# Banded attention: the rotary half swap done by transfers between partitions instead of by TensorE

### What does this kernel compute?

```python
def rope(x, pos):                      # x: rows, heads, 64
    ...
    return jnp.concatenate([x1 * cos - x2 * sin, x2 * cos + x1 * sin], axis=-1)

q = rope(P[..., :A_WIDTH].reshape(B, T, N_HEADS_A, HEAD_DIM), pos)
ka = rope(P[..., A_WIDTH:A_WIDTH + KV_WIDTH_A].reshape(B, T, N_KV_A, HEAD_DIM), pos)
attn = swa_banded(q, ka, va, sink)     # 64-row chunks, each sees itself and two before
```

### What was edited?

The two swap products of each tile leave TensorE's program, with their claims of banks 5 and 6. GpSimd issues four transfers per tile, one for each group of 32 partitions, from `R1` into one of two buffers `RU`, a tile ahead of its cosine product. The sign moves into the sine table. VectorE waits for the transfers, multiplies the buffer by the sine in place in one instruction where it had two out of PSUM, and adds as before. GpSimd's loop over the tiles is written out.

```diff
-    long[1] = np.tile(np.sin(ang), (4, 1))
+    long[1] = np.tile(np.concatenate([-np.sin(ang), np.sin(ang)]), (2, 1))
...
-    RU = TMP[:, 2, 0:768].rearrange("p (a t) -> p a t", t=P)
+    RU = [x.rearrange("p (a t) -> p a t", t=P) for x in (TMP[:, 2, 0:768], SIDE[:, 0:768])]
...
+            def swap_halves(m):
+                at, n = m * P, P if m < TILES else DEC_SEQ
+                for q in range(4):
+                    out, src = slice(q * 32, q * 32 + 32), slice((q ^ 1) * 32, (q ^ 1) * 32 + 32)
+                    e.dma_start(RU[m % 2][out, :, 0:n], R1[src, 0:6, at:at + n]).then_inc(S(f"swapped{m % 2}"), 16)
...
+            def rotary(m):
+                c0, n = m * P, P if m < TILES else DEC_SEQ
+                tok = slice(c0, c0 + n)
                 e.wait_ge(S("rt_free"), 1)
                 e.sem_inc(S("rt_free"), -1)
+                if m < TILES:
+                    swap_halves(m + 1)
                 e.tensor_tensor(RT[:, :, 0:n], R1[:, 0:6, tok], COS[:, tok].unsqueeze(1).broadcast_to([P, 6, n]), ALU.mult).then_inc(S("rt_ready"), 1)
...
-            rotary(P, 0)
-            rotary(P, P)
+            swap_halves(0)
+            rotary(0)
+            rotary(1)
...
-            with e.Fori(0, TILES - 2) as i:
-                store_att(P, i * P, beside=i * P + 2 * P)
+            for i in range(TILES - 2):
+                store_att(P, i * P, beside=i + 2)
...
-            def swapped(i, n):
-                tok = bass.ds(i, n)
-                claim(5, 6)
-                e.matmul(PS[:, 2560:2560 + 4 * n].rearrange("p (a t) -> p a t", a=4), perm, R1[:, 0:4, tok], start=True, stop=True)
-                e.matmul(PS[:, 3072:3072 + 2 * n].rearrange("p (a t) -> p a t", a=2), perm, R1[:, 4:6, tok], start=True, stop=True).then_inc(S("swap_psum"), 1)
...
-                e.wait_ge(S("swap_psum"), 1)
-                e.sem_inc(S("swap_psum"), -1)
-                e.tensor_tensor(RU[:, 0:4, 0:n], PS[:, 2560:2560 + 4 * n].rearrange("p (a t) -> p a t", a=4), sn, ALU.mult)
-                e.tensor_tensor(RU[:, 4:6, 0:n], PS[:, 3072:3072 + 2 * n].rearrange("p (a t) -> p a t", a=2), sn[:, 0:2, :], ALU.mult).then_inc(S("dve_done"), 1)
+                i, n, ru = m * P, P if m < TILES else DEC_SEQ, RU[m % 2]
+                e.wait_ge(S(f"swapped{m % 2}"), 64 * ((5, 4)[m % 2] * l + m // 2 + 1))
+                e.tensor_tensor(ru[:, :, 0:n], ru[:, :, 0:n], SIN[:, i:i + n].unsqueeze(1).broadcast_to([P, 6, n]), ALU.mult).then_inc(S("dve_done"), 1)
```

More of the change, by code:

```diff
@@ L146, in build @@
     raw_dram = nc.dram_tensor("raw_dram", [P, 3 * PAIRS, T], F32, kind="Internal").ap()
-    for_vector = {n + "_psum" for n in ("swap", "score", "cs", "up", "down")}
+    for_vector = {n + "_psum" for n in ("score", "cs", "up", "down")}
     sems = {}
@@ L620, in store_att @@
                 e.sem_inc(S("ot_ready"), -1)
-                move(mix_dram[:, 0:4, bass.ds(c0, n)], OT[:, :, 0:n])
+                move(mix_dram[:, 0:4, c0:c0 + n], OT[:, :, 0:n])
                 if beside is not None:
-                    rotary(n, beside)
+                    rotary(beside)
                 moved()
                 give(e, "ot_free")
-            def rotary(n, c0):
-                tok = bass.ds(c0, n)
+            def swap_halves(m):
[6 more added lines that the diff above has]
+                tok = slice(c0, c0 + n)
                 e.wait_ge(S("rt_free"), 1)
                 e.sem_inc(S("rt_free"), -1)
+                if m < TILES:
+                    swap_halves(m + 1)
                 e.tensor_tensor(RT[:, :, 0:n], R1[:, 0:6, tok], COS[:, tok].unsqueeze(1).broadcast_to([P, 6, n]), ALU.mult).then_inc(S("rt_ready"), 1)
@@ L643, in _ @@
             give(e, "cached_ready")
-            with e.Fori(0, TILES - 2) as i:
-                store_att(P, i * P, beside=i * P + 2 * P)
+            for i in range(TILES - 2):
+                store_att(P, i * P, beside=i + 2)
             store_att(P, SEQ - 2 * P)
-            rotary(DEC_SEQ, SEQ)
+            rotary(TILES)
             store_att(P, SEQ - P)
@@ L842, in _ @@
                 dense8(n % 2, 3 * (n % 2), "dense_psum")
-            e.wait_ge(S("heads_pe"), 1)
-            e.sem_inc(S("heads_pe"), -1)
-            def swapped(i, n):
-                tok = bass.ds(i, n)
-                claim(5, 6)
-                e.matmul(PS[:, 2560:2560 + 4 * n].rearrange("p (a t) -> p a t", a=4), perm, R1[:, 0:4, tok], start=True, stop=True)
-                e.matmul(PS[:, 3072:3072 + 2 * n].rearrange("p (a t) -> p a t", a=2), perm, R1[:, 4:6, tok], start=True, stop=True).then_inc(S("swap_psum"), 1)
             def scores(n, parts):
@@ L918, in tile @@
                 d = tile_groups(i)
-                swapped(i * P, P)
                 raw_group(d[0])
@@ L928, in tile @@
                 raw_group(d[3])
-            swapped(0, P)
             raw_group(0)
@@ L948, in _ @@
             cached = [(0, DEC_SEQ, 0), (1, P, DEC_SEQ)]
-            swapped(SEQ, DEC_SEQ)
             values(DEC_SEQ)
@@ L1607, in _ @@
                 if b == 5:
-                    give(e, "heads_pool", "heads_pe")
+                    give(e, "heads_pool")
                 if b == 0:
@@ L2396, in _, with rotary @@
             e.sem_inc(S("dve_done"), -1)
-            def rotary(i, n, slot):
-                sn = SIN[:, bass.ds(i, n)].unsqueeze(1).broadcast_to([P, 4, n])
-                e.wait_ge(S("swap_psum"), 1)
-                e.sem_inc(S("swap_psum"), -1)
-                e.tensor_tensor(RU[:, 0:4, 0:n], PS[:, 2560:2560 + 4 * n].rearrange("p (a t) -> p a t", a=4), sn, ALU.mult)
-                e.tensor_tensor(RU[:, 4:6, 0:n], PS[:, 3072:3072 + 2 * n].rearrange("p (a t) -> p a t", a=2), sn[:, 0:2, :], ALU.mult).then_inc(S("dve_done"), 1)
+            def rotary(m, slot):
+                i, n, ru = m * P, P if m < TILES else DEC_SEQ, RU[m % 2]
+                e.wait_ge(S(f"swapped{m % 2}"), 64 * ((5, 4)[m % 2] * l + m // 2 + 1))
+                e.tensor_tensor(ru[:, :, 0:n], ru[:, :, 0:n], SIN[:, i:i + n].unsqueeze(1).broadcast_to([P, 6, n]), ALU.mult).then_inc(S("dve_done"), 1)
                 e.wait_ge(S("dve_done"), 1)
                 e.sem_inc(S("dve_done"), -1)
-                give(e, "bank5", "bank6")
                 e.wait_ge(S("rt_ready"), 1)
                 e.sem_inc(S("rt_ready"), -1)
-                e.tensor_tensor(QR[:, :, 0:n], RT[:, 0:4, 0:n], RU[:, 0:4, 0:n], ALU.add)
-                e.tensor_tensor(KR[:, :, slot, 0:n], RT[:, 4:6, 0:n], RU[:, 4:6, 0:n], ALU.add).then_inc(S("dve_done"), 1)
+                e.tensor_tensor(QR[:, :, 0:n], RT[:, 0:4, 0:n], ru[:, 0:4, 0:n], ALU.add)
+                e.tensor_tensor(KR[:, :, slot, 0:n], RT[:, 4:6, 0:n], ru[:, 4:6, 0:n], ALU.add).then_inc(S("dve_done"), 1)
                 e.wait_ge(S("dve_done"), 1)
@@ L2484, in tile @@
                 normalised(1, P, 256)
-                rotary(i * P, P, i % 2)
+                rotary(i, i % 2)
                 raw_lows(range(d[0] - 1, d[1]))
@@ L2489, in tile @@
                 raw_lows(range(d[1], d[3]))
-            rotary(0, P, 0)
+            rotary(0, 0)
             masked(0, P, 256, CST[:, C_AE:C_AE + 256])
@@ L2501, in _ @@
             e.sem_inc(S("kc_ready"), -1)
-            rotary(SEQ, DEC_SEQ, 0)
+            rotary(TILES, 0)
             e.memset(r1flat[:, 0:r0].rearrange("p (a t) -> p a t", a=3)[:, :, 0:1], 0.0).then_inc(S("dve_done"), 1)
```

### What did one profiled run look like?

How to read it: one execution, slowest core, us unless ns; L and a number is a source line. 1 busy time by engine, 2 the same in 40 slices (tenths; PEclk the granted TensorE clock), 3 DMA queues, 4 the chain that set the end, 5 groups by cost and what they waited for, 6 DMA issues and landing times. The chain is left out here.

```text
span 3963.6 us, 84415 instructions
## 1 busy us (share of the span) xinstructions
PE 3560.1 (90%) x32662; PEld 3282.7 (83%) x32662; DVE 1767.5 (45%) x2693; ACT 1299.9 (33%) x2505; POOL 161.4 (4%) x186
## 2 busy tenths in 40 slices
PE   6999799968888999999889987998689799999996
PEld 5988477758878999999879875777588699999995
DVE  3254556534554343333442545554345633333334
ACT  3343545323552111111332444443235511111113
POOL 0010000000100000000200100000100000000002
PEclk8999789979999999999989987999799899999998
DMA  2222200117621111111121132001275211111111
GB/s 86 62 71 85 95 21 27 74 62 260 223 97 35 46 48 42 42 53 42 47 69 51 66 103 72 21 32 69 99 266 207 70 43 43 48 48 48 42 48 55
DMA packets 240704, 298.79 MB, mean 75 GB/s; under 512 B 26616, under 2 KB 195952, under 8 KB 239504
## 3 DMA queue, kind: packets, MB, share of 16 engines
q1 hardware_dynamic: 224656, 229.93, 18.3%
q0 software_dynamic: 15744, 64.65, 4.2%
HBM read 228.91 MB, written 65.63 MB: 74 GB/s over the span
## 5 line engine op out<-in xcount | busy, mean ns | idle before, releaser
L778 PE MATMUL PS<-HH,WH 128*128 128x352 f32 (+2 forms) x3584 | 1192.6, 333 | 64.6 <-PEq L762 64.0
L778 PE MATMUL PS<-HH,WL 128*128 128x352 f32 (+2 forms) x3584 | 1166.1, 325 | 0.0
L778 PE MATMUL PS<-HL,WH 128*128 128x352 f32 (+2 forms) x3584 | 1164.8, 325 | 0.0
L778 PEld LDWEIGHTS PS<-HH,WH 128*128 128x128 f32 x3584 | 686.5, 192 | 82.6 <-issue 78.7
L778 PEld LDWEIGHTS PS<-HH,WL 128*128 128x128 f32 x3584 | 686.4, 192 | 2.7 <-issue 0.3
L778 PEld LDWEIGHTS PS<-HL,WH 128*128 128x128 f32 x3584 | 684.3, 191 | 0.0
L2310 DVE TENSOR_TENSOR WL<-WRAW,WH 128x1024 fp32r<-128x1024 f32 x192 | 236.9, 1234 | 662.0 <-DVEq L2309 661.9
L1522 ACT CAST WH<-WRAW 128x1024 fp32r<-128x1024 f32 x216 | 226.4, 1049 | 656.1 <-ACTq L1531 608.5
L1492 PE MATMUL PS<-GH,WH 128*128 128x352 f32 x1056 | 340.1, 322 | 0.0
L1492 PE MATMUL PS<-GH,WL 128*128 128x352 f32 x1056 | 339.5, 322 | 0.0
L1492 PE MATMUL PS<-GL,WH 128*128 128x352 f32 x1056 | 339.5, 322 | 0.0
(11 more groups left out here) (329 smaller groups left out, 4869.7 us busy)
## 6 DMA issues: line engine op xcount, KB each, us to landing
WRAW<-in_w_gate_up SPq DMA_DIRECT2D x88, 512.0 KB, 3.7
W<-split_dram SPq DMA_DIRECT2D x48, 512.0 KB, 4.6
WRAW<-in_w_down SPq DMA_DIRECT2D x44, 512.0 KB, 3.5
WH<-split_dram SPq DMA_DIRECT2D x40, 512.0 KB, 3.7
WL<-split_dram SPq DMA_DIRECT2D x40, 512.0 KB, 4.6
WRAW<-in_w_in SPq DMA_DIRECT2D x38, 512.0 KB, 3.7
raw_dram<-MIX SPq DMA_DIRECT2D x24, 528.0 KB, 2.6
R<-raw_dram SPq DMA_DIRECT2D x24, 512.0 KB, 3.7
```

The lines of the kernel that those rows point to most:

```text
L778: ins = e.matmul(out, lhs(k, wp), rhs(k, xp), start=first, stop=(k == n - 1 and xp == 1))
```

### How fast was the old version?

| quantity | before |
|---|---|
| median of 3 runs | 3953.09 us (3944.21 to 3955.67) |
| span of the profiled execution | 3963.6 us |
| TensorE matmul busy (PE) | 3560.1 us, 90% |
| VectorE busy (DVE) | 1767.5 us, 45% |
| ScalarE busy (ACT) | 1299.9 us, 33% |
| GpSimd busy (POOL) | 161.4 us, 4% |
| mean granted TensorE clock | 0.934 |

### What was predicted before the run?

TensorE, nearly always at work, was taken to bound the attention: seven full tiles' swaps give 9.0 us per layer, the sample tile perhaps 0.4; two layers 19 us, less 4, leaves 15. Forecast 3938 us, range 3922 to 3958 us.

### What happened to the run time?

Faster: a run takes 0.72% less time than it did.

| quantity | after |
|---|---|
| median of 6 runs | 3932.18 us (3924.21 to 3940.52) |
| the kernel before, 6 runs beside it | 3955.85 us (3944.21 to 3967.59) |
| ratio, 95% interval | 0.9928, 0.991 to 0.9947 |
| profiled execution: span, own time | 3938.7 us, 3940.52 us |

The kernel became faster by 0.72% by the ratio; the medians differ by 23.7 us. In a second comparison, beside the experiments, seventeen more runs of the kernel before gave 3966.42 us (3951.91 to 3983.21) and four of the changed kernel 3935.70 us: ratio 0.992 (0.9906 to 0.9935).

What follows compares the result with a forecast made beforehand.

Steps and rivals of the forecast that it cites:

- The cost of a swap, 1.29 us a tile: TensorE's queue between two projection groups: a swap costs 1.10 us plus 0.19 us in the next matmul, which the change removes.
- The sample tile's 0.4 us: Sample tile of each layer, a quarter of a full tile's size: removing its swap gains perhaps 0.4 us.
- No gain in the first tile: First tile: scores wait 2.85 us for VectorE, held by other work, so TensorE would merely wait longer.
- GpSimd just in time: Each tile: four issues at up to 0.80 us delay GpSimd's cosine product about 3.2 us, still in time for VectorE.
- the strongest way to a slower kernel: Dear issues make GpSimd's cosine product late, scores wait about 2 us in fourteen tiles: about 3981 us; slower by over 0.3%: 0.11.
- The 4 us taken off: Transposes of the probabilities: TensorE, 1.29 us sooner, may wait for VectorE or ScalarE in some tiles, losing 4 us.
- The sum: Both layers' attention: 9.0 us per layer from seven full tiles, perhaps 0.4 from the sample tile; 19 us, less 4, leaves 15.

### Why was the prediction right, and which terms were mis-sized?

**What caused the gain.** TensorE was busy for 91% of the attention before, and the half swap stood in its queue: two products, together 768 columns, that took 1.29 us out of each steady tile. With the products put back, and everything else of the change kept, the time rose from 3935.70 to 3958.97 us, 23.3 of the 30.7 us by which the changed kernel was faster in that comparison; with two thirds of the columns put back it rose by 15.5 us, two thirds of it.

**The cost of a swap, 1.29 us a tile: right.** It was read from starts, not from durations: from the start of the swap to that of the next matmul 1.10 us, and 0.19 us more by which that matmul was slower. The steady tile became shorter by 1.30 us, 24.20 to 22.90 us, and of the twelve tiles that follow the first steady one in the two layers eleven lost 1.29 to 1.35 us. (The twelfth lost 2.89 us; its granted clock was 0.94 before and 1.00 after.) The Trainium skill, "FP8 and Floating Point Precision", section "TensorE Precision Notes", says that true FP32 takes four passes through the array; an estimate by it, 768 columns times four at one column per cycle of the 2.4 GHz level, gives 1.28 us. The trace's 1.29 us agrees.

**The sample tile's 0.4 us: wrong.** The small tile at the end of each layer was to give some 0.4 us; it gave nothing, because its swap stood in a wait that lasts anyway. TensorE's timeline between two transposes of that tile in the first layer, before, then after:

```profile
383.80 0.30 PE L769 MATMUL PS<-CST,SIDE 128*128 128x128 f32 x1
384.10 0.46 PE L850 MATMUL PS<-R,CST 128*128 128x128 f32 x2
384.40 0.33 PE L851 MATMUL PS<-R,CST 128*128 128x64 f32 x2
385.66 0.37 PE L769 MATMUL PS<-CST,TMP 128*32 128x128 f32 x1 [0.93 <-PEq L762]
```

```profile
370.31 0.30 PE L780 MATMUL PS<-CST,SIDE 128*128 128x128 f32 x1
372.16 0.37 PE L780 MATMUL PS<-CST,TMP 128*32 128x128 f32 x1 [1.55 <-PEq L773]
```

From one transpose to the other it is 1.86 us before and 1.85 us after, in the second layer 1.85 us in both: without the swap TensorE waits 1.55 us where it waited 0.93.

**No gain in the first tile: right, but for 0.7 us in one layer.** Its scores wait for VectorE. From the last projection matmul to those scores it took 9.5 and 9.2 us in the two layers before, and 8.8 and 9.2 us after; TensorE's wait there grew from 2.85 to 4.68 us in the first layer and from 2.48 to 5.02 us in the second.

**GpSimd just in time: right, with room.** An issue was put at up to 0.80 us, after a store's; it took 0.57 us, four of them 2.28 us instead of 3.2. The cosine product ended 2.9 us before VectorE's addition. That the later product would hold up VectorE's normalisation was not foreseen; the last section shows it. With the transfers left out the time was 3932.40 us, like the changed kernel's 3935.70 within scatter. The 72 issues took 0.57 to 0.60 us each, so the slow issues that were named as the strongest way to a slower kernel did not come.

**The 4 us taken off: wrong.** The prediction reached 19 us from the queue and then took off 4 us, because TensorE, coming 1.29 us sooner to the transposes of the probabilities, would wait there for VectorE or ScalarE. In six steady tiles those waits were 9.4 us before and 9.5 us after, so the deduction should have been close to nothing. Two lines of ScalarE and one of TensorE, before:

```profile
248.38 1.04 ACT L1522 CAST WH<-WRAW 128x1024 fp32r<-128x1024 f32 x1 [0.35 <-ACTq L1531]
249.34 0.64 ACT L1522 COPY TMP<-PS 128x256 f32<-128x256 f32 x2
250.24 0.63 PE L769 MATMUL PS<-CST,R 128*128 128x128 f32 x4 [1.90 <-PEq L762]
```

ScalarE, after a cast of weights, copied one set of transposes out of PSUM until 249.98 us, and TensorE began the next set at 250.24. The copied set was TensorE's own, begun at 247.30 us, and the next set began 2.94 us behind it. In the same tile of the changed kernel, 240.59 to 243.53 us, it is 2.94 us again: the wait's end moved forward with TensorE. VectorE did become a hindrance in two of the six tiles, as feared, but a cheap one. One of them, after:

```profile
2161.43 2.63 DVE L2447 TENSOR_TENSOR ST<-ST 128x4 f32<-128x4 f32 x1
2164.53 1.22 DVE L2453 TENSOR_TENSOR R<-R,ST 128x1024 f32<-128x1024 f32 x1
2166.05 1.08 PE L780 MATMUL PS<-CST,R 128*128 128x128 f32 x8 [1.36 <-PEq L773]
```

VectorE finished the second half of the probabilities at 2165.75 us and TensorE took them up 0.30 us later, as in the other such tile; the waits were 1.36 and 1.38 us, where 1.18 us (0.89 and 0.29) is usual when no cast stands ahead of the copy.

**The sum: about right, in part by luck.** The attention gave up 20.2 us in one profile of the changed kernel and 18.5 us in another (454.4 us instead of 472.9), about the 19 us before the deduction, but not by those terms alone. The twelve tiles gave 17.2 and 15.9 us, 1.6 us of the former by the higher clock in one of them. The first steady tile became only 0.35 to 0.75 us shorter instead of 1.29, the sample tiles gave nothing, and the remaining 2.1 and 1.2 us lie ahead of the first scores and behind those of the last full tile. In the first steady tile the granted clock was 0.89 to 0.93 in the three profiles without the products (two of the changed kernel, one with the transfers left out), where TensorE had stood idle for 4.7 to 5.0 us right ahead of it, and 0.93 to 1.00 in the three with one or both products, where it had stood idle for 2.2 to 3.0 us. That the longer wait drew the lower clock was not tested.

**What stays open.** The gain was forecast as 15 us. The timed gain, 23.7 us in the first comparison and 30.7 us in the second, is more than that and more than the 18 to 20 us that the attention shows; of this excess the cause is open. With the products back the kernel is still 0.17% faster than before (interval 0.04 to 0.3%), though its attention is only 1.9 us shorter. Among executions of one kernel the time goes with the clock: the eight executions of the kernel before with a mean granted clock of 0.933 or less took 3963.7 to 3983.2 us, the five at 0.936 or more 3951.9 to 3965.4 us. But at the same mean clock, 0.936, the kernel before took 3959.8 to 3965.4 us (three executions) and the changed kernel 3932.5 and 3934.5 us (two), so the mean clock alone does not account for the excess. The stretch ahead of the first layer's attention, where all these kernels run the same matmuls, took 169.5 to 169.9 us at a granted clock of 0.95 or 0.96 in those three profiles without the products, and 172.7 to 172.9 us at 0.94 in the three with one or both. Whether the new program itself shifts those clock stretches, or the few executions did, was not settled; VectorE's product in one instruction instead of two, the banks given back earlier and GpSimd's written-out loop were not tried one by one.

### What carries over to other kernels?

Where one engine is busy nearly all the time, the price of a small operation is its slot in that engine's queue, from its start to the next one's start and on until the neighbour has its usual pace. Where the operation stands in a wait that lasts anyway, as in the sample tile here, it costs nothing, and its removal brings nothing. Work that is issued a tile ahead can go to an idle engine and the DMA queues at no cost that the time shows, as here. Before taking something off for a new wait, see where the awaited work starts: if it is started by the same engine that is sped up, the wait's end moves along with it. And judge some twenty microseconds in four thousand by the distance of two equal steps in the trace, since whole executions differ by as much.

### What did the runs show of the hardware?

GpSimd's product held up VectorE. A small addition of four elements per partition, usually 0.16 us, took 2.63 us and ended at 218.06 us, with GpSimd's product at 218.04; before the change its like took 2.32 us. (It starts at 215.43 us, 0.76 us ahead of the recorded start of the product, so the trace fixes the end of the hold and not its beginning.) In the changed kernel the hold falls into the second half of the normalisation in all twelve tiles that follow the first steady one; before it fell into the first half in eight of them, and with the transfers and their issues left out into the first half in eleven. So it is the issues, 2.28 us ahead of the product, that moved it. In four of the twelve tiles it is the multiplication by the reciprocal that was held, for 3.46 or 3.47 us instead of 1.23. The scores did not notice; the transposes did by 0.2 us in some tiles. The Trainium skill, "GPSIMD Engine Reference", section "1. Specifications", says that GpSimd's SBUF interfaces are shared with VectorE, with contention when VectorE's instruction has two SBUF inputs; the held addition and multiplication have two, and the trace agrees.
